# Causal convolution with two input buffers, its first tap and histories computed by ScalarE one tile ahead

**Trace summary.** The page is one execution under the profiler, slowest core; times in us unless marked ns, Lnnn a source line. Parts: engine busy times, 40 slices in busy tenths (PEclk is TensorE's granted clock), DMA queues, the critical chain, the costliest instruction groups (busy, mean ns, idle before and its releaser), DMA issues.

```text
span 2022.8 us, 39967 instructions
## 1 busy us (share of the span) xinstructions
PE 1964.1 (97%) x13770; PEld 1918.3 (95%) x13770; DVE 936.5 (46%) x1854; ACT 957.0 (47%) x1580; POOL 1241.2 (61%) x555
## 2 busy tenths in 40 slices
PE   7999999999999999999999999899999999999998
PEld 6999988999899999999989999899999999999998
DVE  4222057888636425221052220678885463354422
ACT  4433357777533444433343333577774334444432
POOL 6667754555566665667766677545555666656675
PEclk9999999999999999999999999999999999999999
DMA  4444433445444442444434444335455444434453
GB/s 173 145 145 154 156 103 117 165 172 172 151 147 151 139 145 95 144 145 148 157 111 145 138 158 156 95 119 173 164 171 168 138 146 145 146 104 146 152 170 109
DMA packets 88219, 292.26 MB, mean 144 GB/s; under 512 B 16848, under 2 KB 17872, under 8 KB 88144
## 3 DMA queue, kind: packets, MB, share of 16 engines
q1 hardware_dynamic: 68544, 249.13, 37.5%
q10 hardware_dynamic: 19600, 42.15, 5.9%
HBM read 269.29 MB, written 21.95 MB: 144 GB/s over the span
## 4 chain that ended last, share of the span: by engine, by line
PE 87%; DVE 6%; ACT 3%; DVEq 1%; POOL 1%; issue 1%; DMA 1%; ACTq 0%; SPq 0%; POOLq 0%
PE gb L1154 25%; PE gb L1158 25%; PE gb L1157 25%; PE kb L1349 2%; DVE gb L875 1%; POOL wlo L388 1%; PE kb L1313 1%; PE kb L1305 1%; PE kb L1338 1%; ACT ahi L498 1%; DVE alo L802 1%; PE kb L1331 1%; PE kb L1283 1%; PE gb L1235 1%; PE kb L1197 1%
## 5 line engine op out<-in xcount | busy, mean ns | idle before, releaser
L388 POOL TENSOR_TENSOR wlo<-wraw,whi 128x1024 fp32r<-128x1024 f32 x474 | 1139.9, 2405 | 699.0 <-ACT whi L465 649.9
L1154 PE MATMUL gb<-ahi,whi 128*128 128x336 f32 (+1 forms) x2256 | 717.2, 318 | 12.4 <-ACT bc L558 5.2
L1158 PE MATMUL gb<-ahi,wlo 128*128 128x336 f32 (+1 forms) x2256 | 713.3, 316 | 0.0
L1157 PE MATMUL gb<-alo,whi 128*128 128x336 f32 (+1 forms) x2256 | 712.5, 316 | 0.0
L465 ACT ACTIVATE whi<-wraw 128x1024 fp32r<-128x1024 f32 x469 | 490.0, 1053 | 191.4 <-PE gb L1154 145.5
L1154 PEld LDWEIGHTS gb<-ahi,whi 128*128 128x128 f32 x2256 | 425.6, 189 | 17.6 <-ACT bc L558 6.8
L1157 PEld LDWEIGHTS gb<-alo,whi 128*128 128x128 f32 x2256 | 425.8, 189 | 0.0
L1158 PEld LDWEIGHTS gb<-ahi,wlo 128*128 128x128 f32 x2256 | 424.6, 188 | 0.0
L1154 PE MATMUL gb<-bhi,whi 128*128 128x336 f32 (+1 forms) x1240 | 391.0, 315 | 1.1 <-DVE blo L1108 0.7
L1157 PE MATMUL gb<-blo,whi 128*128 128x336 f32 (+1 forms) x1240 | 388.9, 314 | 0.0
L1158 PE MATMUL gb<-bhi,wlo 128*128 128x336 f32 (+1 forms) x1240 | 388.9, 314 | 0.0
(11 more groups left out here) (197 smaller groups left out, 2032.9 us busy)
## 6 DMA issues: line engine op xcount, KB each, us to landing
wraw<-wts SPq DMA_DIRECT2D x474, 512.0 KB, 3.3
ssm_o<-tail ACTq DMA_DIRECT2D x32, 576.0 KB, 4.0
st<-ssm_in ACTq DMA_DIRECT2D x32, 512.0 KB, 3.3
x<-x_in ACTq DMA_DIRECT2D x2, 672.0 KB, 5.2
pool_o<-tail ACTq DMA_DIRECT2D x2, 540.0 KB, 4.7
y<-fo ACTq DMA_DIRECT2D x4, 256.0 KB, 2.2
tail<-pst_in ACTq DMA_DIRECT2D x2, 480.0 KB, 5.4
conv_o<-cso ACTq DMA_DIRECT2D x48, 13.5 KB, 2.5
```

Of the source, the lines that this page charges most:

```text
L388: pool.tensor_tensor(wlo[:, s, :], wraw[:, s, :], whi[:, s, :].bitcast(F32), ALU.subtract).then_inc(w_lo, 1)
L1154: ins = pe.matmul(gb[bank][:, 0:n], whi[:, slot, w], xh, start=first and j == 0, stop=False)
L1157: pe.matmul(gb[bank][:, 0:n], whi[:, slot, w], xl, start=False, stop=False)
L1158: ins = pe.matmul(gb[bank][:, 0:n], wlo[:, slot, w], xh, start=False, stop=last and j == tiles - 1)
```

**Timings so far.**

| what | value |
|---|---|
| median of 3 runs | 2021.56 us |
| span of the profiled execution | 2022.8 us |
| PE busy over the span | 1964.1 us (97%) |
| DVE busy, ACT busy | 936.5 us (46%), 957.0 us (47%) |
| scan of layer 0, 400 to 450 us: PE, DVE, ACT busy | 50.00, 40.70, 37.04 us of 50 |
| prologue of layer 0, 300 to 350 us: PE, DVE, ACT busy | 46.67, 39.99, 36.19 us of 50 |
| prologue of layer 1, 1280 to 1330 us: PE, DVE, ACT busy | 45.08, 37.10, 33.57 us of 50 |
| one scan step, from one `xp` eviction (400.18) to the next (413.10) | 12.92 us |
| granted TensorE clock in the scan | 1.00 |

**Task.**

```
def depthwise_causal_conv(full, w, b):       # full = history rows, then the new rows
    out = conv(full, w) + b                  # CONV_K = 4 taps per channel
...
full = concatenate([conv0, xbc], axis=1)     # 3 history rows of each sequence
xbc = silu(depthwise_causal_conv(full, conv_w[l], conv_b[l]))
new_conv = full[:, -(CONV_K - 1):]           # an output: the last three rows
xs, bm, cm = split(xbc)                      # 16 + 4 + 4 tiles of 128 channels
...
y, new_ssm = ssd_scan(xs, dt, a_neg, bm, cm, ssm0, front, chunk)
y = rmsnorm((y + d_skip * xs) * silu(z), ssd_norm) @ w_ssd_branch
```

**Change tried.**

`xp` has two sides. The convolution on VectorE is cut in two: `conv_in` scales the product into one side, `conv_taps` adds taps 2 to 4. The first tap is a scaled copy by ScalarE (`first_tap`) into the PSUM bank, which `conv_taps` waits for. In the prologue `conv_in` of tile c+1 stands ahead of `conv_taps` of tile c, and `first_tap` of tile c+1 ahead of SiLU of tile c; histories are written two tiles ahead. In a scan step `conv_in` stays first on VectorE, but `conv_taps` now stands behind the state update (with its wait for `so_free`) and the step's skip term; ScalarE does `first_tap` ahead of the exponentials of `exp_l`. The semaphore `cso_done` starts at 1, and the clearing of `xp` covers both sides.

```
@@ -202,7 +202,7 @@
         sq = sb("sq", [P, RING, T])
-        xp = sb("xp", [P, CW])
+        xp = sb("xp", [P, 2, CW])
         cst = sb("cst", [P, NXBC, SEQS * HIST])
...
@@ -452,6 +453,7 @@
             act.sem_inc(xbc_done, 1)
+            act.sem_inc(cso_done, 1)
             def load_x(half):
...
@@ -537,24 +539,30 @@
                         act.wait_ge(g_full, L * N_G + M0[ph_] + RING * i + j + 1)
                         act.activation(sq[:, j, 0:w], gb[j][:, 0:w], ACT.Square).then_inc(sq_done, 1)
 
-            def history(L, c):
-
-                act.activation(seqs(xp[:, 0:CP], CSTRIDE)[:, :, 0:HIST], seqs(cst[:, c, :], HIST), ACT.Copy).then_inc(hist_in, 1)
+            def history(L, c, side):
+
+                act.activation(seqs(xp[:, side, 0:CP], CSTRIDE)[:, :, 0:HIST], seqs(cst[:, c, :], HIST), ACT.Copy).then_inc(hist_in, 1)
+
+            def first_tap(L, c, side, bank):
+
+                n = CW - HIST
+                act.wait_ge(xp_in, L * NXBC + c + 1)
+                act.wait_ge(hist_in, L * NXBC + c + 1)
+                act.activation(gb[bank][:, 0:n], xp[:, side, 0:n], ACT.Copy, scale=par[:, L, bass.ds(G_CW + CONV_K * c, 1)]).then_inc(tap_in, 1)
 
             def silu_xbc(L, c, dst, pair, side, bank, more=True):
                 cv = gb[bank][:, 0:CW - HIST]
 
-                act.wait_ge(xp_in, L * NXBC + c + 1)
                 act.wait_ge(cso_free[side], L * (NXBC // 2 * 16) + pair * 16 + 16)
-                act.activation(seqs(cso[:, side, 0:SEQS * HIST], HIST), seqs(xp[:, 0:CP], CSTRIDE)[:, :, STEPS:CSTRIDE], ACT.Copy)
-                act.activation(cso[:, side, SEQS * HIST:CKEEP], xp[:, CW - HIST:CW], ACT.Copy).then_inc(cso_done, 1)
-                act.wait_ge(cso_done, L * NXBC + c + 1)
+                act.activation(seqs(cso[:, side, 0:SEQS * HIST], HIST), seqs(xp[:, side, 0:CP], CSTRIDE)[:, :, STEPS:CSTRIDE], ACT.Copy)
+                act.activation(cso[:, side, SEQS * HIST:CKEEP], xp[:, side, CW - HIST:CW], ACT.Copy).then_inc(cso_done, 1)
+                act.wait_ge(cso_done, L * NXBC + c + 2)
                 act.dma_start(conv_out[L * NXBC + c, :, :], cso[:, side, :]).then_inc(cso_free[side], 16)
                 bias = par[:, L, bass.ds(G_CB + c, 1)]
                 act.wait_ge(cv_in, L * NXBC + c + 1)
                 act.activation(seqs(dst[:, 0:SAMPLE], STEPS), seqs(cv[:, 0:CP], CSTRIDE)[:, :, 0:STEPS], ACT.Silu, bias=bias)
                 if more:
-                    history(L, c + 1)
+                    history(L, c + 2, side)
                 act.activation(dst[:, SAMPLE:T], cv[:, CP:CW - HIST], ACT.Silu, bias=bias).then_inc(xbc_done, 1)
 
             def head_rows(L, t):
...
@@ -589,13 +597,14 @@
 
-            def ssd_step(L, t, q, pair, rows, last, g_next=None):
+            def ssd_step(L, t, q, pair, rows, last, g_next=None, more=True):
 
                     first_chunk_state(L, t)
+                    first_tap(L, 2 * N_GROUPS + t + 1, 1 - q, XS_BANK)
                     exp_l(L, t + 1, 1 - q)
-                    silu_xbc(L, 2 * N_GROUPS + t + 1, xs[:, 1 - q, :], pair, 1 - q, XS_BANK, rows)
+                    silu_xbc(L, 2 * N_GROUPS + t + 1, xs[:, 1 - q, :], pair, 1 - q, XS_BANK, more)
                 z = z_at(t, last)
...
@@ -651,7 +660,9 @@
                 act.wait_ge(s_hist, (L + 1) * 16)
-                history(L, 0)
+                history(L, 0, 0)
+                first_tap(L, 0, 0, 1)
+                history(L, 1, 1)
...
@@ -670,6 +681,7 @@
                         head_rows(L, 0)
+                    first_tap(L, c + 1, (c + 1) % 2, (2 + c) % RING if c < 2 * N_GROUPS - 1 else XS_BANK)
                     silu_xbc(L, c, bc[:, c, :], c // 2, c % 2, (1 + c) % RING)
...
@@ -689,7 +701,7 @@
                     ssd_step(L, KI - TILES_PER_GROUP + j, j % 2, (KI - TILES_PER_GROUP) // 2 + N_GROUPS + (j + 1) // 2,
-                             j < TILES_PER_GROUP - 2, j == TILES_PER_GROUP - 1)
+                             j < TILES_PER_GROUP - 2, j == TILES_PER_GROUP - 1, more=j < TILES_PER_GROUP - 3)
                 act.dma_start(ph, pst_in[L, :, :, :]).then_inc(s_ph, 16)
...
@@ -856,23 +868,27 @@
                         dve.tensor_copy(ob[:, RING * i + j, 0:w], gb[j][:, 0:w]).then_inc(g_out, 1)
                         dve.drain()
 
-            def conv(L, c, m, bank):
+            def conv_in(L, c, m, bank, side):
 
                 dve.wait_ge(g_full, L * N_G + m + 1)
                 dve.wait_ge(cso_done, L * NXBC + c)
-                h3 = seqs(xp[:, 0:CP], CSTRIDE)
+                b = xp[:, side, :]
+                h3 = seqs(b[:, 0:CP], CSTRIDE)
                 raw = gb[bank][:, 0:T]
                 dve.tensor_tensor(h3[:, :, HIST:CSTRIDE], seqs(raw[:, 0:SAMPLE], STEPS), seqs(rpre[:, 0:SAMPLE], STEPS), ALU.mult)
-                dve.tensor_tensor(xp[:, CP + HIST:CW], raw[:, SAMPLE:T], rpre[:, SAMPLE:T], ALU.mult).then_inc(g_out, 1)
+                dve.tensor_tensor(b[:, CP + HIST:CW], raw[:, SAMPLE:T], rpre[:, SAMPLE:T], ALU.mult).then_inc(g_out, 1)
                 dve.drain()
                 dve.sem_inc(xp_in, 1)
-                dve.wait_ge(hist_in, L * NXBC + c + 1)
+
+            def conv_taps(L, c, bank, side):
+
                 n = CW - HIST
                 cv = gb[bank][:, 0:n]
-                dve.tensor_scalar(cv, xp[:, 0:n], pcol(L, G_CW + CONV_K * c), None, ALU.mult)
+                dve.wait_ge(tap_in, L * NXBC + c + 1)
                 for k in range(1, CONV_K):
-                    dve.drain()
-                    ins = dve.scalar_tensor_tensor(cv, xp[:, k:k + n], pcol(L, G_CW + CONV_K * c + k), cv, ALU.mult, ALU.add)
+                    ins = dve.scalar_tensor_tensor(cv, xp[:, side, k:k + n], pcol(L, G_CW + CONV_K * c + k), cv, ALU.mult, ALU.add)
+                    if k < CONV_K - 1:
+                        dve.drain()
                 ins.then_inc(cv_in, 1)
 
             def group_b(g):
...
@@ -910,7 +926,7 @@
                 if not last:
-                    conv(L, 2 * N_GROUPS + t + 1, M0["ssd"] + 2 * t + 1, XS_BANK)
+                    conv_in(L, 2 * N_GROUPS + t + 1, M0["ssd"] + 2 * t + 1, XS_BANK, 1 - q)
...
@@ -925,6 +941,8 @@
                 dve.wait_ge(yi_full, kt + 1)
                 dve.scalar_tensor_tensor(t_a[:, 0, :], xs[:, q, :], pcol(L, G_D + t), kb[0][:, 0:T], ALU.mult, ALU.add).then_inc(y_read, 1)
                 dve.drain()
+                if not last:
+                    conv_taps(L, 2 * N_GROUPS + t + 1, XS_BANK, 1 - q)
                 if j == TILES_PER_GROUP - 1 and not last:
                     group_b(g_next)
                 if not last:
...
@@ -1025,12 +1043,17 @@
                     dve.tensor_tensor(lst[96:128, :], lst[96:128, :].bitcast(F32), cum[96:128, 0:T], ALU.subtract).then_inc(ss_done, 1)
 
                 between = {0: dt_1, 1: dt_2, 2: dt_3, N_GROUPS + 1: rows}
+                conv_in(L, 0, M0["bc"], 1, 0)
                 for c in range(2 * N_GROUPS):
-                    conv(L, c, M0["bc"] + c, (1 + c) % RING)
+                    if c < 2 * N_GROUPS - 1:
+                        conv_in(L, c + 1, M0["bc"] + c + 1, (2 + c) % RING, (c + 1) % 2)
+                    else:
+                        conv_in(L, c + 1, M0["ssd"], XS_BANK, (c + 1) % 2)
+                    conv_taps(L, c, (1 + c) % RING, c % 2)
                     if c in between:
                         between[c]()
                     dve.drain()
-                conv(L, 2 * N_GROUPS, M0["ssd"], XS_BANK)
+                conv_taps(L, 2 * N_GROUPS, XS_BANK, 0)
                 dve.memset(bcur[:, 0, :], 0.0)
                 clear_acc()
                 dve.wait_ge(bt_free, (L + 1) * N_GROUPS)
```

More of the change, by code:

```diff
@@ L341, in build @@
         hist_in = sem("conv_history_in_place")
+        tap_in = sem("conv_first_tap_ready")
         cso_done = sem("conv_rows_staged")
@@ L766, in _ @@
             dve.memset(cm[:, :, :, :], 0.0)
-            dve.memset(xp[:, :], 0.0)
+            dve.memset(flat(xp), 0.0)
             dve.memset(halfr[HEAD_DIM:P, :].bitcast(F32), 0.0)
```

**Outcome.** The edit cost 2.3% of the run time.

The changed kernel takes 2069.21 us (median of 4 runs, 2065.66 to 2069.71) against 2021.49 us (median of 4 runs, 2020.99 to 2024.52): the ratio is 1.0228, with a 95% interval of 1.0215 to 1.0241, so it is slower by 2.3%, about 46 us (the two medians lie 47.7 us apart). The forecast was 2023.5 us, with 2019 to 2032 us as its range and 0.34 for slower. The profiled execution took 2065.66 us, its span is 2063.9 us, and that span is 41.1 us longer than the one of before.

The account below looks back on a forecast made before the run. TensorE was taken as fully busy in the scan, with waits to save only in the prologue. From 2021.6 us, less 1 for the prologue, plus 3 for the scan, came 2023.6; predicted 2023.5 us, range 2019 to 2032 us.

Parts of the forecast that it names:

- TensorE has no idle time in the scan, so VectorE's saving there brings nothing: Scan: TensorE is busy 50.00 of 50 us, so work that VectorE sheds there gains nothing.
- The store's landing sets when the taps can start: Scan: store lands 4.0 us after issue, at about 415.9; convolution ready at about 419.2 instead of 416.9 us.
- SiLU therefore ends about 0.2 us later, and TensorE is held 0 to 0.2 us per step: Scan: later SiLU holds TensorE's y product in each of 30 steps; with 0.1 us each, 3 us.
- The strongest way to slower: Scan: store-to-store ring about as long as the 12.92 us step; store 0.3 us later adds 9 us, 2031 us.
- The prologue gives back about 0.5 us per layer: Prologue: shorter waits of TensorE for SiLU give a net gain of about 0.5 us per layer, 1 us in all.
- the early waits for SiLU: Prologue, layer 0: TensorE's waits of 2.4 us, expected to grow by 1 to 2 us as first taps lengthen ScalarE's chain.
- the two late ones: Prologue, layer 0: TensorE's two later waits for SiLU, 2.2 us, expected to vanish.
- ScalarE's first tap delays the exponentials by 0.2 us: Scan: ScalarE's own first tap pushes the exponentials, with 0.31 us of idle time ahead of them, back by 0.2 us.

**Why the forecast was some 46 us too low.**

The main cause: in the looped steps of the scan (12 per layer, written as a loop over a register) the load of SiLU's table, 1.28 us, stands behind ScalarE's wait for the convolution's taps, and the change made those taps end late, behind the wait for the previous step's state store. That turned off-path work into a ring: store (4.06 us), second half of the state update, skip term, three taps, table load, SiLU, eviction of `ysb`, TensorE's y product, output and state sum on VectorE, next store. The ring takes 14.55 us, where TensorE has 12.92 us of work per step. With a one-element SiLU ahead of the wait, so that the table loads while ScalarE waits, and all else as changed, the kernel took 2030.19 us instead of 2069.21 us, against 2022.63 us before on that chip. Both halves are needed: with the load left where it was and taps 2 to 4 put back right behind the eviction, it took 2025.08 us.

Point by point:

- *TensorE has no idle time in the scan, so VectorE's saving there brings nothing.* Right. TensorE was busy 50.00 of 50 us before; after, VectorE was 17 us less busy over the span, and the kernel slower.
- *The store's landing sets when the taps can start.* Right, and nearly right in size. The forecast put the landing at 4.0 us after the issue and the end of the taps 2.3 us later than before. In the looped step read, the store took 4.06 us and VectorE waited 1.46 us for it. Its last tap ended 6.4 us after the eviction into `xp` began (420.72 to 427.12); before it was 3.8 us, so the delay was 2.6 us. With the taps put ahead of that wait, even with half of the state update still ahead of them, the kernel took 2026.73 us.
- *SiLU therefore ends about 0.2 us later, and TensorE is held 0 to 0.2 us per step.* Wrong, and this is the term that failed. The forecast names no table load: it lets SiLU begin as soon as the taps end, at 419.2 us, as if the 1.28 us ahead of SiLU's old start (a load at 417.65 us, SiLU at 418.95 us) did not depend on the taps. In the loop they do: the load began 0.10 to 0.12 us after the last tap in all 24 looped steps, and ScalarE idled 24.8 us before it in the 12 of layer 0. Put behind the forecast's own 419.2 us, the load would have had SiLU begin at about 420.6 us, 1.65 us late; less the 0.21 us of idle time of the eviction behind it, that is an estimate of 1.4 us per looped step, some 35 us in 24. Measured, TensorE waited 12.0 and 13.5 us in the looped steps of the two layers, 1.0 and 1.1 us per step, and each step grew by 1.6 and 1.8 us; 3 us had been forecast for 30 steps.
- *The clock.* Not in the sum at all. After seven of the 24 waits, each of them 1.2 to 1.6 us long, the granted clock fell from 1.00 to 0.50 for some 3 us, at most 5.1 and 6.8 us of lost work in the looped steps of the two layers. Waits and dips make at most 37.4 of the 41.1 us by which the profiled span grew.
- *The strongest way to slower: the ring grows with a store that lands 0.3 us late, 2031 us.* The ring was the right mechanism, and the load was missing from it. Without the load its length is 13.27 us by the trace, 0.35 us over 12.92, though the store landed only 0.06 us later than the 4.0 us assumed: its other links together are 0.3 us longer than the 12.92 us that the forecast gave the ring. That the kernel with the load off the path took 2030.19 us, close to these 2031 us, is in part luck: its five runs lie between 2025.76 and 2036.04 us.
- *The prologue gives back about 0.5 us per layer.* Not borne out. In the profiled execution of the changed kernel the prologues were 0.6 and 0.1 us shorter; the early waits for SiLU grew by 2.3 us in layer 0 (forecast: 1 to 2 us), and the two late ones fell from 2.2 to 0.2 us. But with the taps of the scan put back in their old place the whole kernel was 2.5 us slower than before, not 1 us faster. In the five profiled executions that have the new prologue, that of layer 0 took 45.0 us three times and 48.1 us twice, those two with a granted clock of 0.93 in 289 to 335 us. That of layer 1 took 45.3 us once and 46.5 to 46.9 us four times (before: 45.4 us), with a mean granted clock of 0.93 to 0.96 in all five, where the one profiled execution of before has 1.00. That a lower clock took back what the prologue gained fits these numbers; whether the longer early wait brings it was not settled.
- *ScalarE's first tap delays the exponentials by 0.2 us.* Right: they began 2.73 us after the eviction into `xp` did, and 2.56 us before. It is no cause of the slow-down: with the first tap of the scan on VectorE the kernel still took 2065.21 us. The tap shows as 0.29 us in two unrolled steps.

The Trainium skill, "ScalarE: Activation LUTs", section "What ACT_TABLE_LOAD costs", gives about 1283 ns for the load and about 1380 ns of drain on top. The first figure is this trace's, 1283 ns in all 12 looped steps; the second does not show as time on the engine, since SiLU began 1.29 us after the load did (427.24 to 428.53 us).

What stays open: that the register operation for the bias's address is what keeps the load behind the wait is read from the order of the instructions (looped steps against unrolled ones and the prologue, where no register is needed and the load runs ahead). It was not tested by taking the register away.

**What to carry to other kernels.**

Before work is moved so that its end comes later, look at what follows it, in every step and not in one: a table load that costs nothing in the profile of before can still stand behind the wait, and costs its full length once the wait is real. Here four of the 24 looped steps of before already had the load 0.11 us after the last tap. Compare a looped step with an unrolled one as well; where the load comes late, a one-element activation of the same function ahead of the wait took it off the path here. And be wary of putting a transfer's landing into a ring whose length is already that of the busiest engine's step: taps behind the store wait cost 44 us here with the table load behind them and 5 to 8 us (2030.19 against 2025.08 us; ratios 1.0051 and 1.0012) with the load out of the way, and taps just ahead of it almost nothing.

**What the runs showed of the hardware that was not expected.**

- The same source line's table load ran ahead of the semaphore wait with constants and behind it with a loop register: 0.40 us after the row copies in an unrolled step, and in a looped one 2.43 us after them, 0.12 us behind the last tap. Why the register makes the difference was not tested.
- A single idle stretch of TensorE of 1.2 us in a step otherwise fully busy was followed by a drop to 1.2 GHz (granted clock 0.50) for some 3 us, though not after every such stretch. In layer 0 the drops came after waits of 1.21, 1.36 and 1.46 us, and not after four others of 1.27 to 1.41 us; in layer 1 they came after waits of 1.28 to 1.63 us, and not after the longest, 1.81 us.
